# Describing eleven whole and twenty partial state copies as strided rows of 2 KB

## The chip, the cores and the metric

The kernel runs on one core of one Trainium2 chip. The metric is the device time of one execution in microseconds (us), lower being better. The work is shared by TensorE (PE in the rows), VectorE (DVE), ScalarE (ACT), GpSimd (POOL) and SyncE (SP), and data moves on 16 DMA engines. DMAs issued by SyncE go through queue q1 of the profile, those issued by GpSimd through q0.

## The reference, cut to what matters

One step of a hybrid decoder layer is computed for a prompt of 512 positions and for 8 running sequences of 4 new positions each. Every running sequence has 2048 past positions in a paged cache (for the stick-breaking heads) and a state of the last 2048 keys and values (for the dilated-window heads).

```python
k_past = jnp.take(cache_k_sb, page_table, axis=0).reshape(DB, past_len, H_SB, HEAD_DIM)
v_past = jnp.take(cache_v_sb, page_table, axis=0).reshape(DB, past_len, H_SB, HEAD_DIM)
o_sb_s = sb_sample(qa_s, ka_s, va_s, k_past, v_past, sb_logit_bias)
kc = jnp.concatenate([state_k_win, kd_s], axis=1)
vc = jnp.concatenate([state_v_win, vd_s], axis=1)
...
return (...,
        kc[:, n_buf + T - keep_s:], vc[:, n_buf + T - keep_s:])
```

Here `n_buf` is 2048, `T` is 4 and `keep_s` is 2048. So two of the outputs are the old states, moved up by four positions, with four new rows at the end. A position is 8 heads of 64 floats, 2 KB. For each of the 8 sequences, and for keys and values, 2044 positions (4088 KB) are copied unchanged from an input in DRAM to an output in DRAM: 16 copies.

## The kernel before, in words

The kernel is written engine by engine, with a hand-made order and semaphores. Each engine runs its instructions in the order in which the program lists them. Its stages follow one another, and between the stages around the change all engines meet (`end_stage`, L254).

The stage of the projections comes first. Then comes the stage of the prompt's attention (from L550): eight heads of stick-breaking attention and eight of dilated attention, TensorE, VectorE and ScalarE working on data that lie in SBUF. In this stage SyncE loads a table of counts (L594) and the window keys of sequence 0 (L595), and GpSimd starts the first 11 of the 16 state copies, whole ones, one right after another (L600 and L601). `MOVED` is this 11.

Then comes the stage of the running sequences (from L847), over 8 sequences of 16 pages. SyncE loads, for each sequence, 16 key pages and 16 value pages (`load`, L934 to L939; 256 KB each, 128 partitions with a row of 2 KB), and the window keys and window values (`window`, L583 to L588: one DMA of 1024 KB and three of 256 KB for each). It waits for a free one of 8 key slots or 8 value slots before each load. TensorE turns a key page (L1002), multiplies it with the queries (L1013), turns window keys (L1058), weighs window values (L1089) and value pages (L1040), and makes the running sums (L1028).

GpSimd copies, for each sequence, the queries of the dilated heads (L1160) and of the pages (L1163). In the turns of sequences 1 to 5 it also issues one of the remaining five state copies each, in four pieces (L1165 to L1168); `PIECES` is this 4. A piece is issued when TensorE has scored a certain group of four pages. The window keys of the next sequence are issued by SyncE in step 1 of a sequence, the window values in step 10 (L959 to L962).

`move_state` (L568) makes one such copy or piece. Nothing in the kernel reads what it writes; only the last wait of SyncE (L2351) counts them, 16 for each DMA.

The later stages (output projection, the routing of the experts, the experts) do not use `move_state`.

Of the kernel before, what the change touches and what calls it, by code (L numbers as in the profile page):

```python
# [38 lines left out]
DB, DT = 8, 4  # L39
# [5 lines left out]
DH = H * HD  # L45
# [4 lines left out]
WIN = 2048  # L50
# [114 lines left out]
def build(nc, x_prompt, x_sample, cache_k_sb, cache_v_sb, page_table, state_k_win, state_v_win,  # L165
# [4 lines left out]
    with ExitStack() as ctx:  # L170
# [22 lines left out]
        def sem(name):  # L193
            name = AGAIN.get(name, ON_FROM.get(name, (name, 0))[0])
            if name not in made:
                made[name] = ctx.enter_context(nc.semaphore(name))
            return made[name]
# [365 lines left out]
        bias = small[:, 0:8]  # L563
        bias_ht = small[:, 8:40].rearrange("p (h t) -> p h t", h=H)

        MOVED, PIECES = 11, 4

        def move_state(pool, n, piece=0, pieces=1):  # L568
            b = n // 2
            to, frm = ((k_win_sample, state_k_win), (v_win_sample, state_v_win))[n % 2]  # L570
            size = (WIN - DT) * DH // pieces
            at = piece * size
            pool.dma_start(to[b].rearrange("w h d -> (w h d)")[at:at + size],
                           frm[b].rearrange("w h d -> (w h d)")[DT * DH + at:DT * DH + at + size])\
                .then_inc(sem("window_moved"), 16)

        def region(kb):
# [19 lines left out]
        @part("pool")  # L597
        def _(pool):
            pool.wait_ge(sem("counts_in"), 2 * 16)
            for n in range(MOVED):  # L600
                move_state(pool, n)  # L601
            pool.wait_ge(sem("v_sb_out"), 2 * 16)
            pool.wait_ge(sem("v_dil_out"), (1 + DB) * 16)
# [552 lines left out]
        @part("pool")  # L1156
        def _(pool):
            for b in range(DB):
                pool.wait_ge(sem("dw_scores"), b + 1)
                pool.tensor_copy(q_b, q_wide[:, :, b:b + 1, :].rearrange("p c o n -> p (c o) n"))\  # L1160
                    .then_inc(sem("q_b_ready"), 1)
                pool.wait_ge(sem("quad_scored"), QUADS * b + 2)
                pool.tensor_copy(q_page.rearrange("p (h t) -> p h t", h=H), q_s["sb"][:, :, b * DT:(b + 1) * DT])\  # L1163
                    .then_inc(sem("q_page_ready"), 1)
                if 1 <= b <= 2 * DB - MOVED:  # L1165
                    for piece in range(PIECES):
                        pool.wait_ge(sem("quad_scored"), QUADS * b + piece + 2)
                        move_state(pool, MOVED + b - 1, piece, PIECES)  # L1168
# [1235 lines left out]
```

## Time and profile before

| | |
|---|---|
| median of three runs | 2394.16 us (2392.17 to 2395.36) |
| the profiled execution's own time | 2397.96 us |
| its span, first to last instruction | 2396.1 us |
| busy in the span: PE, DVE, ACT, POOL | 90%, 61%, 37%, 16% |
| mean granted TensorE clock | 0.944 of full speed |
| moved by the DMA engines | 568.64 MB, mean 237 GB/s |
| the sixteen state copies among it | 11 of 4088 KB, 20 of 1022 KB |

The profile comes from one execution. Times in its rows count from the first instruction of the span. A row of a timeline gives start, duration, engine, line of the kernel, operation and tiles, and in brackets how long the engine had been idle and what ended that. For a DMA issued by GpSimd or SyncE the duration is that of the issuing instruction, not of the transfer. In the rows on DMA queues a packet is one record of a DMA engine, and the share is the time of these records over that of 16 engines. Each DMA also leaves records of 4 bytes, which raise its semaphore.

### The profile page before, as it was taken

The numbers are of one execution on the slowest core, as the hardware profiler recorded it, in microseconds if no ns is written. First come the engines' busy times: TensorE is split into PE (matmuls) and PEld (weight loads), VectorE is DVE, ScalarE is ACT, GpSimd is POOL, SyncE is SP. The second block draws the span as 40 slices with busy tenths as digits, with TensorE's granted clock in tenths as the row PEclk, the third lists the DMA queues.
The fourth block names the chain that finished last, engine by engine and source line by source line (L and its number), as shares of the span: only waits on it lengthen the run. The fifth ranks groups of instructions, "written<-read, shape, count | busy, mean of one in ns | idle before, by whom it ended". The sixth has DMA issues, their size and how long they took to land.

```text
span 2396.1 us, 38221 instructions
## 1 busy us (share of the span) xinstructions
PE 2155.5 (90%) x13433; PEld 1770.8 (74%) x13433; DVE 1458.1 (61%) x3054; ACT 882.5 (37%) x1327; POOL 392.2 (16%) x393
## 2 busy tenths in 40 slices
PE   7998986667677889998999789999999999999996
PEld 7997774434443359955768679989999989989985
DVE  4252332222222247689989577777877777777777
ACT  3224644433333122233646423333333333333332
POOL 0011000000000000000000243333333333333320
PEclk9999987878788899999999999999999999999998
DMA  4226986888888311133446789999999999999982
GB/s 134 90 91 211 333 293 206 299 292 297 290 290 297 99 35 54 36 101 99 166 164 252 286 322 324 314 316 306 315 312 305 312 314 315 318 313 316 313 290 73
DMA packets 224542, 568.64 MB, mean 237 GB/s; under 512 B 18305, under 2 KB 96802, under 8 KB 221762
## 3 DMA queue, kind: packets, MB, share of 16 engines
q1 hardware_dynamic: 175186, 328.19, 41.4%
q0 software_dynamic: 49264, 239.23, 28.2%
q8 instruction: 57, 0.93, 0.2%
q14 instruction: 35, 0.29, 0.0%
HBM read 528.68 MB, written 105.12 MB: 265 GB/s over the span
## 4 chain that ended last, share of the span: by engine, by line
PE 73%; SPq 8%; DVE 8%; DMA 4%; issue 3%; ACT 3%; POOL 0%; DVEq 0%; ACTq 0%
PE psum L2103 21%; PE psum L2094 16%; PE psum L406 7%; PE psum L1598 5%; PE psum L1877 5%; PE psum L2084 3%; SPq L938 3%; SPq L936 3%; PE psum L1900 3%; PE psum L1458 2%; DMA sample<-in_cache_v_sb_dram 1%; SPq L587 1%; DVE gate_table L1826 1%; PE psum L738 1%; PE psum L726 1%
## 5 line engine op out<-in xcount | busy, mean ns | idle before, releaser
L2103 PE MATMUL psum<-expert_parts 128*128 128x512 f32 x2304 | 552.4, 396 | 0.8 <-DVE expert_parts L2222 0.8
L2103 PEld LDWEIGHTS psum<-expert_parts 128*128 128x128 f32 x2304 | 428.5, 189 | 87.7 <-DVE expert_parts L2222 1.8
L2094 PE MATMUL psum<-h_parts,expert_parts 128*128 128x384 f32 x2304 | 444.1, 341 | 2.9 <-DVE expert_parts L2217 1.5
L2094 PEld LDWEIGHTS psum<-h_parts,expert_parts 128*128 128x128 f32 x2304 | 402.8, 189 | 10.8 <-issue 1.8
L2164 ACT ACTIVATE expert_parts<-peer 128x1024 fp32r<-128x1024 f32 x128 | 135.8, 1061 | 360.0 <-PE psum L2103 332.6
L2217 DVE TENSOR_TENSOR expert_parts<-psum,expert_parts 128x512 fp32r<-128x512 f32 x192 | 132.7, 691 | 147.9 <-ACT expert_parts L2158 147.9
L2260 DVE SCALAR_TENSOR_TENSOR kept<-experts,kept 128x1024 f32<-128x1024 f32 x160 | 204.8, 1280 | 9.4 <-DMA experts<-in_peer_v_dram,kept 4.1
L2069 POOL DMA_INDIRECT experts<-in_peer_v_dram,kept x160 | 181.5, 1134 | 70.1 <-issue 47.5
L1877 PE MATMUL psum<-h_whole,gate_table 128*128 128x384 f32 x512 | 181.4, 499 | 10.5 <-ACT gate_table L1929 10.5
L406 PE MATMUL psum<-projection_parts 128*128 128x256 f32 (+1 forms) x1440 | 173.4, 282 | 3.8 <-DVE projection_parts L512 3.8
L406 PEld LDWEIGHTS psum<-projection_parts 128*128 128x128 f32 (+1 forms) x1440 | 169.5, 174 | 5.9 <-issue 3.9
L2158 ACT ACTIVATE expert_parts<-psum 128x512 fp32r<-128x512 f32 x192 | 114.8, 598 | 151.8 <-PE psum L2084 145.2
L2222 DVE TENSOR_TENSOR expert_parts<-peer,expert_parts 128x1024 fp32r<-128x1024 f32 x128 | 155.7, 1217 | 0.0
L2064 POOL DMA_INDIRECT experts<-in_peer_u_dram,kept x96 | 96.1, 1001 | 326.3 <-DVE experts L2244 191.7
L1877 PEld LDWEIGHTS psum<-h_whole,gate_table 128*128 128x128 f32 x512 | 94.2, 194 | 67.5 <-issue 18.2
L2064 POOL DMA_INDIRECT peer<-in_peer_u_dram,kept x62 | 79.7, 1285 | 364.0 <-DVE peer L2244 358.7
L2084 PE MATMUL psum<-kept,peer 128*128 128x128 f32 x768 | 116.6, 275 | 17.2 <-DVE expert_parts L2217 16.7
L1204 ACT ACTIVATE sample<-psum 128x512 f32<-128x512 f32 x128 | 75.3, 595 | 143.3 <-PE psum L1002 143.3
L2244 DVE SCALAR_TENSOR_TENSOR experts<-experts,kept 128x1024 f32<-128x1024 f32 x96 | 116.4, 1217 | 0.0
L2084 PEld LDWEIGHTS psum<-kept,peer 128*128 128x128 f32 x768 | 96.2, 141 | 24.8 <-DVE expert_parts L2217 17.9
L1002 PE MATMUL psum<-kept,sample 128*128 128x128 f32 x512 | 92.4, 309 | 24.5 <-DMA sample<-in_cache_k_sb_dram 15.1
L1002 PEld LDWEIGHTS psum<-kept,sample 128*128 128x128 f32 x512 | 62.7, 155 | 69.6 <-issue 37.4
(283 smaller groups left out, 2896.9 us busy)
## 6 DMA issues: line engine op xcount, KB each, us to landing
peer<-in_peer_v_dram SPq DMA_DIRECT2D x128, 512.0 KB, 5.2
peer<-in_peer_u_dram SPq DMA_DIRECT2D x96, 512.0 KB, 5.5
sample<-in_cache_k_sb_dram SPq DMA_DIRECT2D x128, 256.0 KB, 4.5
sample<-in_cache_v_sb_dram SPq DMA_DIRECT2D x128, 256.0 KB, 3.0
gates_dram<-gate_table SPq DMA_DIRECT2D x12, 2048.0 KB, 7.1
experts<-gates_dram SPq DMA_DIRECT2D x32, 768.0 KB, 6.7
out_dram<-in_state_k_win_dram POOLq DMA_DIRECT2D x6, 4088.0 KB, 82.0
out_dram<-in_state_v_win_dram POOLq DMA_DIRECT2D x5, 4088.0 KB, 82.1
```

Of the source, the lines that this page charges most:

```text
L406: last = pe.matmul(bank(u % 4)[0:r, 0:WC], lhsT=x_r[:, x, k, t * P:t * P + r], rhs=w_in_r[g % 2][:, y, k, :], start=(n == 1), stop=(n == 3 ...
L1002: last = pe.transpose(bank(j % 2)[:, pair * P:(pair + 1) * P], k_page[j % K_SLOTS][:, pair * P:(pair + 1) * P], ident)
L1877: last = pe.matmul(bank(6)[:, 0:ND], lhsT=early_t[e % 2][:, k, :], rhs=h1_f[:, k, :], start=(k == 0), stop=(k == KD - 1))
L2064: pool.indirect_dma_start(out=u_rows[p], out_offset=None, in_=peer_u, in_offset=index(q, p))\
L2069: pool.indirect_dma_start(out=v_rows[p], out_offset=None, in_=peer_v, in_offset=index(q - 1, p))\
L2084: last = pe.transpose(bank(7)[:, k % 4 * P:(k % 4 + 1) * P], u_sb[s][:, k * P:(k + 1) * P], ident)
L2094: last = pe.matmul(bank(6)[:, 0:ND], lhsT=u_t[s][:, a, k, :], rhs=h1_r[:, b, k, 0:ND], start=(k == 0 and n == 0), stop=(k == KD - 1 and n ...
L2103: last = pe.matmul(bank(2 * t + half), lhsT=weight[s][:, a, t * P:(t + 1) * P], rhs=v_r[s][:, b, half * 512:(half + 1) * 512], start=(firs ...
L2164: act.activation(v_r[s][:, 0, :], v_sb[s], ACT.Copy).then_inc(sem("v_high"), 1)
L2217: dve.tensor_tensor(u_t[s][:, 1, ks, :], bank(7).rearrange("p (k j) -> p k j", k=4), u_t[s][:, 0, ks, :], ALU.subtract).then_inc(sem("u_lo ...
L2222: dve.tensor_tensor(v_r[s][:, 1, :], v_sb[s], v_r[s][:, 0, :], ALU.subtract).then_inc(sem("v_low"), 1)
L2260: dve.scalar_tensor_tensor(y, v_rows[p], dots_act[:, p:p + 1], y, ALU.mult, ALU.add).then_inc(sem("added"), 1)
```

## The change

`move_state` describes the same bytes in another way. Before, a copy or a piece is one run of elements. After, it is a list of rows of 2 KB (one position each), and the list is taken in a stride: row number `a * G + g`, with `a` from 0 to 72, and `g` from 0 to `G - 1`, is taken with `g` as the outermost index and `a` as the second. For a whole copy of 2044 rows `G` is 28, for a piece of 511 rows `G` is 7. Number, order and place of the DMAs, their waits and their semaphore stay.

```diff
-        MOVED, PIECES = 11, 4
+        MOVED, PIECES, STRIDE = 11, 4, 73
 
         def move_state(pool, n, piece=0, pieces=1):
             b = n // 2
             to, frm = ((k_win_sample, state_k_win), (v_win_sample, state_v_win))[n % 2]
-            size = (WIN - DT) * DH // pieces
+            size = (WIN - DT) // pieces
             at = piece * size
-            pool.dma_start(to[b].rearrange("w h d -> (w h d)")[at:at + size],
-                           frm[b].rearrange("w h d -> (w h d)")[DT * DH + at:DT * DH + at + size])\
+            pool.dma_start(to[b].rearrange("w h d -> w (h d)")[at:at + size, :].rearrange("(a g) c -> g a c", a=STRIDE),
+                           frm[b].rearrange("w h d -> w (h d)")[DT + at:DT + at + size, :].rearrange("(a g) c -> g a c", a=STRIDE))\
                 .then_inc(sem("window_moved"), 16)
```

## Rows read from the trace of the kernel before

**Rows 1.** The page: the span, and the shares of the chain that ended last.
```profile
span 2396.1 us, 38221 instructions
...
PE 73%; SPq 8%; DVE 8%; DMA 4%; issue 3%; ACT 3%; POOL 0%; DVEq 0%; ACTq 0%
```

**Rows 2.** Stretches: us, then busy PE, PEld, DVE, ACT, POOL, then PEclk, DMA share, GB/s.
```profile
214.00:348.00 134.00, 122.20 (x691) 95.33 (x690) 53.06 (x109) 87.75 (x126) 2.45 (x6) 0.93 1.01 344
352.00:367.00 15.00, 11.39 (x59) 10.81 (x58) 0.85 (x2) 4.42 (x8) 0.00 (x0) 0.64 0.03 13
417.00:468.00 51.00, 36.09 (x381) 21.61 (x377) 11.47 (x32) 20.21 (x33) 2.62 (x7) 0.83 0.87 288
...
688.00:734.00 46.00, 34.02 (x370) 19.49 (x374) 11.88 (x35) 19.56 (x32) 0.29 (x1) 0.90 0.83 264
```

**Rows 3.** GpSimd in order of time up to 400 us: start, us, instruction, idle before.
```profile
80.97 0.95 POOL L338 DMA_DIRECT2D out_dram<-kept  x1 [80.53 <-ACT kept L459]
81.92 0.58 POOL L340 DMA_DIRECT2D out_dram<-kept  x1
...
211.01 0.54 POOL L573 DMA_DIRECT2D out_dram<-in_state_k_win_dram  x1 [2.85 <-DMA prompt_attention<-in_count_prompt_dram]
```

**Rows 4.** GpSimd in order of time, 365 to 830 us, the same columns.
```profile
417.35 0.21 POOL L1163 COPY sample<-attention 128x32 f32<-128x32 f32 x1 [21.75 <-PE psum L1013]
...
432.75 0.49 POOL L573 DMA_DIRECT2D out_dram<-in_state_v_win_dram  x1 [14.66 <-PE psum L1013]
439.40 0.49 POOL L573 DMA_DIRECT2D out_dram<-in_state_v_win_dram  x1 [6.16 <-PE psum L1013]
454.64 0.49 POOL L573 DMA_DIRECT2D out_dram<-in_state_v_win_dram  x1 [14.76 <-PE psum L1013]
455.12 0.30 POOL L1160 COPY sample<-attention 128x128 f32<-128x128 f32 x1
...
687.67 0.21 POOL L1163 COPY sample<-attention 128x32 f32<-128x32 f32 x1 [12.51 <-PE psum L1013]
...
734.40 0.21 POOL L1163 COPY sample<-attention 128x32 f32<-128x32 f32 x1 [41.88 <-PE psum L1013]
```

**Rows 5.** Waits of TensorE from 417 to 688: us in total, times, longest.
```profile
PE psum L1058 <- DMA w_out_sb<-in_state_k_win_dram: 31.1, 5, 7.8
PE psum L1040 <- DMA sample<-in_cache_v_sb_dram: 21.4, 13, 3.6
...
PE psum L1002 <- DMA sample<-in_cache_k_sb_dram: 9.2, 5, 2.6
```

**Rows 6.** Waits of TensorE from 688 to 734, the same columns.
```profile
PE psum L1040 <- DMA sample<-in_cache_v_sb_dram: 6.0, 7, 1.5
...
PE psum L1058 <- DMA w_out_sb<-in_state_k_win_dram: 1.2, 1, 1.2
```

**Rows 7.** DMA queues from 418 to 688: packets, MB, share of 16 engines.
```profile
q1 hardware_dynamic: 31732, 58.65, 68.0%
q0 software_dynamic: 640, 20.93, 19.9%
```

**Rows 8.** DMA queues from 688 to 734, the same columns.
```profile
q1 hardware_dynamic: 6572, 12.15, 83.5%
```

**Rows 9.** DMA queues from 300 to 340, the same columns.
```profile
q0 software_dynamic: 256, 13.28, 99.0%
```

**Rows 10.** DMA queues from 80 to 90, the same columns.
```profile
q0 software_dynamic: 304, 1.11, 37.5%
```

**Rows 11.** DMA issues of the whole span: count, size of one, us to landing.
```profile
out_dram<-in_state_v_win_dram POOLq DMA_DIRECT2D x12, 1022.0 KB, 6.5
...
w_out_sb<-in_state_k_win_dram SPq DMA_DIRECT2D x21, 256.0 KB, 8.0
...
prompt_attention<-in_state_k_win_dram SPq DMA_DIRECT2D x3, 256.0 KB, 53.9
```

**Rows 12.** SyncE in order of time, 425 to 485: start, us, instruction.
```profile
433.42 4.99 SPq L587 DMA_DIRECT2D w_out_sb<-in_state_k_win_dram  x3
```

## The prediction

> **What bounds the kernel now.** I read the chain first: TensorE holds 73% of the 2396.1 us, and transfers with SyncE's queue 12% [rows 1]. The state copies are on no chain themselves; they matter only through what they keep waiting. So I looked for the stretches in which they run. There are two.
>
> The eleven whole copies are issued from 211.0 us on, 0.5 us each [rows 3]. From 214 to 348 the DMA engines are full (share 1.01, 344 GB/s), and TensorE is busy for 122 of 134 us [rows 2]: the attention of the prompt needs nothing from DRAM then. From 352 to 367 the DMA share is 0.03, while TensorE still ends its stage [rows 2]. The whole copies are thus hidden, with some 15 us to spare.
>
> The twenty pieces run beside the pages. The copies of the queries mark the turns of the sequences: 417.35 to 687.67 are the five turns with pieces, 687.67 to 734.40 is one without [rows 4]. That is 270.32 / 5 = 54.1 us against 46.7 us, so four pieces lengthen a turn by 7.3 us. In both kinds the DMA share is 0.83 to 0.87, while TensorE is busy 36 of 51 and 34 of 46 us [rows 2]: transfers are the bound here. The waits say which ones. For window keys TensorE waits 31.1 / 5 = 6.2 us a turn with pieces and 1.2 without; for value and key pages it waits (21.4 + 9.2) / 5 = 6.1 against 6.0 [rows 5, 6]. So 5.0 of the 7.3 us are window keys, and the place shows why: the second and third piece are issued at 432.75 and 439.40 [rows 4], and the window keys at 433.42 [rows 12], between them. The other 2.3 us show in no wait for a DMA; TensorE's granted clock is 0.83 in a turn with pieces and 0.90 in the one without [rows 2].
>
> **What a piece costs an engine now.** In 418 to 688 the twenty pieces are 640 records, 32 for each: sixteen packets of data, one on each engine, and sixteen of 4 bytes. They take 19.9% of 270 us on 16 engines, 860 us, or 860 / 320 = 2.69 us for one packet of 65.4 KB [rows 7]. So each piece holds every engine once, for 2.69 us. Two pieces hold it 5.4 us, of which the window keys show 5.0; the first and fourth hold it another 5.4 us, of which 0 (waits) to 2.3 us (turn) are seen.
>
> **What changes, part by part.** The count of the DMAs, their order and their waits stay. Three things change.
>
> First, the issue. GpSimd now describes 511 rows for a piece and 2044 for a whole copy. The nearest row is the store of 512 rows at 80.97, 0.95 us, against 0.58 us for the one of 32 rows behind it [rows 3]: 0.4 us for 480 rows. A piece gains 0.4 us and a whole copy 1.6 us, 18 us for the eleven, more if the descriptions have to wait for room. Eighteen us end at 235 us, and GpSimd has nothing else to do until the stage ends near 367 [rows 2], so I count 0. Behind the fourth piece the copy of the dilated queries (455.12) moves by 0.4 us [rows 4]; I count 0, and 2 us for five turns if it were on the path.
>
> Second, the whole copies. Two prices of a 2 KB row are at hand: 2.69 us for 65.4 KB is 84 ns for 2 KB; a page row in the turn without pieces takes 83.5% of 46 us on 16 engines, 615 us, over 12.15 MB / 2048 B = 5930 rows, 104 ns [rows 8]. Eleven copies are 22484 rows, 1405 for each of 16 engines, 118 to 146 us; on 14 engines 1606 each, 135 to 167 us. They took 134 us before, at 99.0% of 640 us for 13.28 MB, or 98 ns for 2 KB [rows 9]. From 214 that ends between 332 and 381. Up to 367 nothing waits. I count 0, with 5 us at the worst end, where the first pages would share the engines.
>
> Third, the pieces. The outermost index of a piece has seven values, 73 rows each. The store of 512 rows moved 1.11 MB with its neighbour in 304 records, 32 of which belong to the semaphores: 4 KB a record, two rows of one partition, which lie apart in DRAM [rows 10]. So a DMA engine walks the second index within one value of the outer one. I therefore take it that one value of the outermost index stays on one engine. Then a piece runs on seven engines, and holds each of these for 73 rows at 84 to 104 ns, 6.1 to 7.6 us, where it held all for 2.69. If the rows were dealt to all 16, each would carry 32 rows, 2.7 to 3.3 us, nearly as now. The trace has no copy whose outermost index has seven values, so these are the two ends.
>
> The Trainium skill speaks against the change here: "DMA: Bandwidth & Descriptors", in the section on why a DMA increments its semaphore by 16, says that a DMA runs on the largest number of engines up to 16 that divides the slowest dimension of both sides, which would be 7 for a piece and 14 for a whole copy, and that GpSimd's DMAs take consecutive engines from a cursor that moves on. No run here shows it. By that rule the sum is the one of the forecast.
>
> A page and a window need all 16 engines, so they come at the pace of the slowest. If the second and the third piece fall on different engines, the window keys pay 6.1 to 7.6 us in place of 5.4: 0.7 to 2.2 us a turn. If both fall on the same engines they pay 12.2 to 15.2: 6.8 to 9.8 us. The first and the fourth piece hold 3.4 to 4.9 us more each, of which 0 to 2.3 / 5.4 = 0.43 is seen: 0 to 4.2 us a turn. For five turns: 3.5 to 32 us on different engines, 34 to 70 us on the same. Nothing is freed elsewhere: the bytes are the same. I take +20 us, from the first of these, since an engine that a piece does not hold runs ahead meanwhile and has that lead when the next piece holds it. The profiled execution gives 2397.96 + 20 = 2418 us; it lies 3.8 us above the median, so the median should be 2394.2 + 20 = 2414 us.
>
> **The rivals.** A: even hold. The rows are dealt to all 16 engines, or the leads hide the unevenness, or the description is merged back into long runs (then the copy leaves 16 packets a piece as before). Each engine is held for 2.7 us; the time is 2394, give or take 4. For it: waits for pages hardly feel the pieces today [rows 5, 6].
>
> B: faster. Now a packet of 65.4 KB stands whole in front of the window keys. In the prompt's stage three loads of 256 KB took 53.9 us beside the whole copies, against 8.0 us later [rows 11]: their rows got through about one for each long packet. With short packets the keys alternate with the pieces, and a piece can finish behind them, when engines have time. If half of the 5.0 us goes, that is 12 us, 2382; if all goes, 25 us, 2369. It decides on whether the keys' 56 rows an engine (1792 KB / 2 KB / 16) pass before the piece's. At one packet for one packet, with two rows in the piece's, 56 rows of keys let 73 rows of the piece through and nothing is won; it needs 32 rows an engine or better odds for the keys.
>
> C: much slower. Pieces fall on the same engines, or a row from DRAM to DRAM costs more than a page row: 34 to 70 us, 2428 to 2464. At 150 ns a row the whole copies would end near 425 us and share the engines with the first turn as well.
>
> **How the numbers follow.** The forecast (uneven hold on different engines, +4 to +32) gets 0.47, A 0.20, B 0.17, C 0.16. About 0.2%, 5 us, is what a measurement of this kernel tells from no change. Faster 0.17, same 0.20, slower 0.63. The range leaves out the far half of B (below 2386) and of C (above 2450).
>
> **What would show it.** In the profile after: queue q0 in the pieces' turns with records of 2 or 4 KB instead of 65 KB (right if some 5100 to 10200 records of data stand for 320); pieces landing in 9 to 15 us where it was 6.5 [rows 11]; the three early window loads landing far sooner than 53.9 us; turns of 55 to 60 us with more waiting for window keys; whole copies that still end before 367. If pieces land in about 6 us with short records, the hold is even and A or B is right. If the turns shorten and the wait for window keys falls, B is right. If the whole copies run past 367 us, rows are dearer than I take them, and C is right.

## The result: faster by 1%, not slower

The changed kernel takes 2372.47 us (median of four runs, 2366.38 to 2375.51), the kernel before 2394.76 us beside it. The ratio is 0.9901, with a 95% interval of 0.9874 to 0.9929: 22 us faster. The prediction was 2414 us.

The profiled execution of after took 2375.51 us, 22.4 us less than that of before (2397.96). The times of the queries' copies divide it:

| | before | after | difference |
|---|---|---|---|
| start of the sequences' stage (first L1163) | 369.42 us | 380.83 us | +11.4 |
| turn of sequence 0 | 47.93 | 48.14 | +0.2 |
| five turns with pieces, each | 54.06 | 48.27 | 5 x -5.8 = -29.0 |
| the turn of sequence 6, without pieces | 46.73 | 43.33 | -3.4 |
| all that follows | | | -1.6 |

So the change costs where I counted nothing, and gains where I expected the loss. The turn of sequence 6 can't be read alone: between its two marks SyncE issues 41 DMAs before and 37 after. Over the six turns from sequence 1 on it issues 237 in both kernels, and these six are 317.1 us before and 284.7 after.

The page of after, span and shares of the chain (answers to [rows 1]):

```profile
span 2373.7 us, 38221 instructions
...
PE 70%; DVE 7%; issue 7%; SPq 7%; DMA 4%; POOLq 3%; ACT 2%; POOL 1%; DVEq 0%; ACTq 0%
```

"issue" has grown from 3% to 7%, and POOLq is new on the chain. The timeline of GpSimd after shows what they are (answers to [rows 3, 4]):

```profile
211.53 1.30 POOL L573 DMA_DIRECT2D out_dram<-in_state_k_win_dram  x1 [2.81 <-DMA prompt_attention<-in_count_prompt_dram]
...
217.67 1.22 POOL L573 DMA_DIRECT2D out_dram<-in_state_v_win_dram  x1
302.56 1.21 POOL L573 DMA_DIRECT2D out_dram<-in_state_k_win_dram  x1 [83.67 <-issue]
...
307.39 1.21 POOL L573 DMA_DIRECT2D out_dram<-in_state_k_win_dram  x1
...
380.83 0.22 POOL L1163 COPY sample<-attention 128x32 f32<-128x32 f32 x1
...
429.22 0.89 POOL L573 DMA_DIRECT2D out_dram<-in_state_v_win_dram  x1
444.63 0.88 POOL L573 DMA_DIRECT2D out_dram<-in_state_v_win_dram  x1 [14.52 <-PE psum L1013]
```

Six whole copies are issued at 1.2 us each. Then GpSimd stands for 83.7 us, and the other five follow from 302.56 us on. The DMA engines' busy share from 285 to 303, in 40 slices, tells when the six are done:

```profile
DMA  9899989754432222232222222222222222100000
```

A long tail on few engines, then nothing (the last packet of the six ends at 301.5 us), and only then the seventh copy. The chain of after shows the price, with start, us and what:

```profile
304.51 72.40 POOLq L260
```

L260 lies in `end_stage`: GpSimd drains there until 376.9 us, and the next stage begins 11.4 us later than before. The drain lasts until its copies have landed, in both kernels: the last packet ends at 359.2 us before and 376.2 after, the drain at 360.9 and 376.9. The instruction before (count, ns, start):

```profile
L260 POOLq DRAIN  x1: 145406/145406/145406, 215.5 to 215.5; - x1
```

In 352 to 367, empty before at a share of 0.03 [rows 2], the engines are now at 0.87. The stretches of after (columns as in [rows 2]):

```profile
285.00:303.00 18.00, 14.85 (x69) 11.19 (x69) 3.75 (x11) 3.70 (x6) 0.44 (x1) 0.81 0.38 143
352.00:367.00 15.00, 10.25 (x52) 9.85 (x52) 0.46 (x2) 4.45 (x8) 0.00 (x0) 0.68 0.87 297
429.00:476.00 47.00, 34.60 (x369) 20.82 (x373) 11.48 (x32) 19.86 (x32) 4.03 (x6) 0.85 0.94 327
670.33:713.66 43.33, 34.90 (x386) 20.21 (x378) 12.01 (x35) 19.85 (x33) 0.51 (x3) 0.85 0.82 259
```

In a turn with pieces the DMA share is 0.94, where it was 0.87. TensorE's waits in the five turns of after (answers to [rows 5]), and the two DMA queues (answers to [rows 7]):

```profile
PE psum L1040 <- DMA sample<-in_cache_v_sb_dram: 28.7, 19, 4.3
...
PE psum L1058 <- DMA w_out_sb<-in_state_k_win_dram: 5.3, 3, 1.8
PE psum L1002 <- DMA sample<-in_cache_k_sb_dram: 4.1, 5, 1.0
```

```profile
q1 hardware_dynamic: 32151, 59.42, 71.8%
q0 software_dynamic: 12160, 20.98, 24.4%
```

The wait for window keys is gone but for 5.3 us, that for value pages is 7 us longer. The three waits for DMAs together fall from 61.7 to 38.1 us; another 7.4 of the 29.0 us lie in TensorE's busy time, 186.4 us before and 179.0 after, at a granted clock of 0.80 and 0.86. Queue q0 has 12160 records for the same 20.9 MB. In the trace each piece leaves 7 x 37 packets of data (36 of 4 KB, two rows each, and one of 2 KB), 324 records of 8 bytes (9 x 36), and 25 of 4 bytes: 20 x 608 = 12160. The records don't name their engine; seven odd packets a piece, one for each list of 73 rows, say that a piece runs on seven engines, as I took it, and as the Trainium skill has it ("DMA: Bandwidth & Descriptors", section on why a DMA increments its semaphore by 16). The pieces land later than before (answers to [rows 11]):

```profile
out_dram<-in_state_v_win_dram POOLq DMA_DIRECT2D x12, 1022.0 KB, 12.5
```

What got shorter is seen on SyncE. Its page loads in the five turns, before and after: operation, count, ns of the issuing instruction (shortest, median, longest).

```profile
L938 SPq DMA_DIRECT2D sample<-in_cache_v_sb_dram x80: 337/338/2662, 420.5 to 682.7; - x80
...
L938 SPq DMA_DIRECT2D sample<-in_cache_k_sb_dram x78: 332/338/3047, 417.3 to 687.7; - x78
```

```profile
L938 SPq DMA_DIRECT2D sample<-in_cache_k_sb_dram x80: 332/338/347, 430.9 to 669.6; - x80
...
L938 SPq DMA_DIRECT2D sample<-in_cache_v_sb_dram x80: 337/338/342, 432.1 to 660.6; - x80
```

Beside pieces in packets of 65 KB, an instruction of SyncE that issues a page load could stand for 3.05 us; beside short packets none takes over 0.35 us (one for a window up to 1.81). Added up over the five turns, SyncE's 196 issuing instructions take 119.1 us before, and its 200 take 79.0 us after. That is 40 us, more than the whole gain of these turns. In the five turns of before they take 46.9 us more than if each were as short as the shortest of its kind; 42.7 of these lie in instructions during which a packet of a piece is under way, though such packets are under way for only 31% of the time.

From issue to landing, most loads got slower and not faster. The DMAs in the five turns, before and then after: count, size of one, median us to landing.

```profile
sample<-in_cache_v_sb_dram SPq DMA_DIRECT2D x80, 256.0 KB, 3.0
sample<-in_cache_k_sb_dram SPq DMA_DIRECT2D x78, 256.0 KB, 5.6
...
w_out_sb<-in_state_k_win_dram SPq DMA_DIRECT2D x5, 1024.0 KB, 8.3
...
w_out_sb<-in_state_k_win_dram SPq DMA_DIRECT2D x15, 256.0 KB, 8.2
```

```profile
sample<-in_cache_k_sb_dram SPq DMA_DIRECT2D x80, 256.0 KB, 7.9
sample<-in_cache_v_sb_dram SPq DMA_DIRECT2D x80, 256.0 KB, 6.5
...
w_out_sb<-in_state_k_win_dram SPq DMA_DIRECT2D x5, 1024.0 KB, 5.8
...
w_out_sb<-in_state_k_win_dram SPq DMA_DIRECT2D x15, 256.0 KB, 6.4
```

Only the window keys land sooner. The pages, 160 of some 200 loads, take longer, and yet the turns are shorter: the pages are issued sooner.

### The profile page after: what moved, and what is told of

Read it like the earlier page. It is cut to its first block, busy times and chain, and to the rows that moved or that the text cites. A ratio compares the mean times of both kernels' runs of the same rounds, so it can differ in the third digit from the quotient of the medians.

```text
span 2373.7 us, 38221 instructions
## 1 busy us (share of the span) xinstructions
PE 2148.4 (91%) x13433; PEld 1765.4 (74%) x13433; DVE 1459.2 (61%) x3054; ACT 881.9 (37%) x1327; POOL 408.3 (17%) x393
## 4 chain that ended last, share of the span: by engine, by line
PE 70%; DVE 7%; issue 7%; SPq 7%; DMA 4%; POOLq 3%; ACT 2%; POOL 1%; DVEq 0%; ACTq 0%
PE psum L2103 21%; PE psum L2094 17%; PE psum L406 7%; PE psum L1598 5%; PE psum L1877 5%; PE psum L2084 3%; POOLq L260 3%; PE psum L1900 3%; SPq L936 3%; SPq L938 2%; PE psum L1458 2%; DMA sample<-in_cache_v_sb_dram 2%; DVE gate_table L1826 1%; PE psum L1002 1%; DMA sample<-in_cache_k_sb_dram 1%
## 5 line engine op out<-in xcount | busy, mean ns | idle before, releaser
L2069 POOL DMA_INDIRECT experts<-in_peer_v_dram,kept x160 | 182.5, 1141 | 70.1 <-issue 47.5
L2084 PE MATMUL psum<-kept,peer 128*128 128x128 f32 x768 | 115.9, 274 | 16.0 <-DVE expert_parts L2217 15.5
L2084 PEld LDWEIGHTS psum<-kept,peer 128*128 128x128 f32 x768 | 95.7, 141 | 23.6 <-DVE expert_parts L2217 16.7
```

The source lines that it names most:

```text
L2069: pool.indirect_dma_start(out=v_rows[p], out_offset=None, in_=peer_v, in_offset=index(q - 1, p))\
L2084: last = pe.transpose(bank(7)[:, k % 4 * P:(k % 4 + 1) * P], u_sb[s][:, k * P:(k + 1) * P], ident)
```

## The theory, and a rival

Theory: in these turns SyncE's own time is the bound. Its timeline of after (start, us of issuing, DMAs) shows the pace:

```profile
441.94 0.34 SPq L938 DMA_DIRECT2D sample<-in_cache_k_sb_dram  x1
442.56 0.39 SPq L584 DMA_DIRECT2D w_out_sb<-in_state_k_win_dram  x1
443.14 2.12 SPq L587 DMA_DIRECT2D w_out_sb<-in_state_k_win_dram  x3
...
454.21 1.56 SPq L938 DMA_DIRECT2D sample<-in_cache_v_sb_dram  x2
456.68 0.34 SPq L938 DMA_DIRECT2D sample<-in_cache_k_sb_dram  x1
457.91 1.56 SPq L938 DMA_DIRECT2D sample<-in_cache_v_sb_dram  x2
460.36 0.34 SPq L938 DMA_DIRECT2D sample<-in_cache_k_sb_dram  x1
```

Three page loads come every 3.69 us, 1.23 us for one: SyncE loads the page's number into a register, works out the address, and issues. A window adds 3.0 us (442.28 to 445.26). A turn's 32 pages and two windows make 32 x 1.23 + 2 x 3.0 = 45.4 us, and SyncE can't run through a turn in less. In the five turns of before it has 2.4 us of gaps over 0.15 us among 270.3 us. For TensorE, and so for its clock, it waits only once, for 0.6 us:

```profile
SPq L938 <- PE psum L1002: 0.6, 1, 0.6
```

So what its issuing instructions stand still should go one to one into the turn. In the trace of before a pair of page loads, 1.56 us above, once takes this:

```profile
456.08 3.89 SPq L938 DMA_DIRECT2D sample<-in_cache_v_sb_dram  x2
```

Rival: the transfers set the turn, SyncE is only held up along with the engines, and what helps is that window keys share an engine packet by packet (rival B of the prediction).

## The experiments

The table has all of them: the median, its ratio to the kernel before on the same chip, one of the five turns, SyncE's issuing in the five turns (the sum over its single issuing instructions in the trace), its gaps over 0.15 us, and what 2 KB of a state copy take of an engine in them (packets of data alone). From turn to ns, a row tells of one execution. It lay up to 9 us off the median: 2403.8 us in whole_long_on_14, 2388.5 in six_in_rows, 2363.6 in values_from_pool.

| kernel | us | ratio (95%) | turn us | issuing us | gaps us | ns for 2 KB |
|---|---|---|---|---|---|---|
| before | 2394.8 | 1 | 54.1 | 119.1 | 2.4 | 83.9 |
| after | 2372.5 | 0.9901 (0.9874 to 0.9929) | 48.3 | 79.0 | 9.2 | 85.8 |
| pieces_in_rows | 2363.3 | 0.9867 (0.9847 to 0.9887) | 48.3 | 77.2 | 11.9 | 86.4 |
| whole_in_rows | 2406.2 | 1.0051 (1.0032 to 1.007) | 53.8 | 118.8 | 2.7 | 85.1 |
| whole_long_on_14 | 2394.3 | 1.0001 (0.9986 to 1.0015) | 54.9 | 123.2 | 3.4 | 85.5 |
| six_in_rows | 2395.9 | 1.0017 (1.0003 to 1.0031) | 53.3 | 115.7 | 2.8 | 83.1 |
| pieces_long_on_7 | 2370.9 | 0.9909 (0.9891 to 0.9927) | 49.9 | 91.1 | 6.2 | 83.5 |
| pieces_on_16 | 2395.7 | 1.0009 (0.9998 to 1.0021) | 54.7 | 87.8 | 33.0 | 125.3 |
| pieces_on_16_rows | 2351.9 | 0.9831 (0.9814 to 0.9849) | 45.9 | 77.4 | 3.5 | 84.4 |
| pieces_unaligned_7 | 2363.6 | 0.9875 (0.9852 to 0.9897) | 47.8 | 79.2 | 9.4 | 84.8 |
| rows_off_by_4_bytes | 2358.7 | 0.986 (0.9832 to 0.9888) | 47.5 | 77.1 | 7.8 | 106.1 |
| runs_8k_on_16 | 2352.0 | 0.9831 (0.9804 to 0.9858) | 46.5 | 79.8 | 3.3 | 84.5 |
| runs_32k_on_16 | 2373.7 | 0.9916 (0.9893 to 0.9938) | 51.3 | 104.2 | 2.6 | 82.9 |
| no_pieces | 2349.6 | 0.9827 (0.9807 to 0.9846) | 45.6 | 76.3 | 1.8 | |
| no_pieces_sync_busy | 2412.5 | 1.0079 (1.005 to 1.0107) | 54.2 | 76.0 | 1.7 | |
| pieces_moved | 2373.1 | 0.9928 (0.9905 to 0.9952) | 50.2 | 98.6 | 3.3 | 83.0 |
| values_from_pool | 2358.2 | 0.9852 (0.9826 to 0.9877) | 48.4 | 66.6 | 24.6 | 84.3 |

One sum holds through all of them. Take SyncE's issuing and its gaps off the six turns from sequence 1 on, and 176 to 181 us are left, its work with registers (233 us in no_pieces_sync_busy, which adds to just that). Before: 317.1 us are 134.6 of issuing, 2.7 of gaps and 179.8; after: 284.7 are 93.0, 11.1 and 180.6. So the kernels' turns differ by what SyncE's issuing takes and by the gaps in which it waits.

### Each half of the change alone

The pieces alone, and the whole copies alone, in rows; the other kind stays one run of elements, as before:

```diff
+            if pieces == 1:
...
+            else:
+                pool.dma_start(to[b].rearrange("w h d -> (w h d)")[at:at + size].rearrange("(a g c) -> g a c", g=7, c=512),
...
```

```diff
+            if pieces == 1:
+                pool.dma_start(to[b].rearrange("w h d -> (w h d)")[at:at + size].rearrange("(a g c) -> g a c", g=28, c=512),
...
+            else:
...
```

> The eleven whole copies are described as before (one run of elements), the twenty pieces as after (rows of 2 KB, seven values of the outermost index). The theory that the change is two opposite effects (the pieces gain 5.8 us in each of five turns, and the whole copies lose 11.4 us because GpSimd stops for room after six of them and reaches the end of the stage late): the stage of the sequences starts near 368 us as before, the turns take 48 us, and the time is some 2394 - 33 = 2361 us, below both kernels. The rival, that the whole copies in rows are part of the gain (they bring the turns into another order): turns near 54 us and a time near 2394 us.

> The opposite half: whole copies in rows, pieces as before. The theory of two opposite effects: GpSimd stands still for some 84 us after the sixth copy, the stage of the sequences starts near 380 us, the turns stay at 54 us, and the time is 2394 + 11 = 2405 us. The rival (the gain comes from the whole copies): 2383 us or less.

By the medians against before on the same chip (2392.83 us), the pieces alone are worth -29.5 us, the whole copies alone +13.4 us. The sum, -16.1 us, is 6 us from the change's own -22.3; the intervals of the three, 4 to 7 us to either side, can hold that. With the whole copies alone GpSimd again stands for 80.6 us behind the sixth, and the stage of the sequences starts at 377.57 us in place of 369.42. With the pieces alone it starts at 367.29.

### Why the whole copies cost: room, or engines?

Whole copies on 14 engines as in the change, but in runs of 37 KB, so with few descriptions (`c=9344`); and only the first six of them in rows of 2 KB. Both cuts are shown against whole_in_rows.

```diff
-  "(a g c) -> g a c", g=28, c=512
+  "(a g c) -> g a c", g=28, c=9344
```

```diff
-            if pieces == 1:
+            if pieces == 1 and n < 6:
```

> The whole copies in the order of the change (28 values of the outermost index, so 14 engines), but in four runs of 37.4 KB for each value; the pieces as before. Theory that the whole copies lose because 146 descriptions an engine fill the room for six copies and GpSimd then stands still: with 8 an engine it doesn't, the stage of the sequences starts near 367 us, 2394 us. Theory that 14 engines in place of 16 are what makes them late: the copies end near 370 us, the stage starts near 376 us, 2403 us.

> Six of the eleven whole copies in rows (28 values of the outermost index, as in the change), the other five and the pieces as before. Theory that the room for descriptions makes the whole copies late (147 an engine, six copies fit, the seventh has to wait until all six have landed): now GpSimd issues all eleven at once, the stage of the sequences starts near 367 us, 2394 us. Theory that rows on 14 engines are themselves slower: the stage starts 5 us later or more, 2399 us or more.

Neither costs more than 0.2%, and in neither does GpSimd stand still; the stage of the sequences starts at 370.08 and 367.53 us. In six_in_rows it goes on at once behind the sixth:

```profile
217.47 1.22 POOL L574 DMA_DIRECT2D out_dram<-in_state_v_win_dram  x1
218.69 0.57 POOL L578 DMA_DIRECT2D out_dram<-in_state_k_win_dram  x1
```

### Why the pieces gain: which engines, which packets?

In all of these the whole copies stay as before, and the pieces are dealt out in another way than in pieces_in_rows: to seven engines in runs of 37 KB (pieces_long_on_7), to 16 engines in runs of 2044 bytes (pieces_on_16), and to seven engines in runs of 2336 bytes (pieces_unaligned_7):

```diff
-  "(a g c) -> g a c", g=7, c=512
+  "(a g c) -> g a c", g=7, c=9344
```

```diff
-  "(a g c) -> g a c", g=7, c=512
+  "(a g c) -> g a c", g=16, c=511
```

```diff
-  "(a g c) -> g a c", g=7, c=512
+  "(a g c) -> g a c", g=7, c=584
```

The fourth, pieces_on_16_rows, cuts a state into pieces of 512, 512, 512 and 508 rows, so that whole rows of 2048 bytes can go to 16 engines; the last twelve rows are a DMA of their own.

```diff
+            at = 512 * piece
+            for rows in ((512,) if piece < 3 else (496, 12)):
+                g = 16 if rows > 16 else rows
+                pool.dma_start(to[b].rearrange("w h d -> w (h d)")[at:at + rows, :].rearrange("(a g) c -> g a c", g=g),
...
+                at += rows
```

> Whole copies as before; the pieces on seven engines, but in long packets: 7 values of the outermost index, four runs of 37.4 KB each. Theory of the packet length: on the seven engines each row of a page or window waits for a packet of some 1.5 us, four times over, so the waits for window keys come back, and turns take 54 us or more, 2394 us or more. Theory of the number of engines: turns near 48 us, 2361 us.

> Whole copies as before; the pieces in short packets too, but on all 16 engines: 16 values of the outermost index, 32 runs of 2044 bytes each. Theory that the length of a packet is what matters (a page or window row waits for one packet of the copy, 2.7 us or 0.16 us): turns as with rows on seven engines, 48 us or a little less since the hold is even, 2361 us or a little less. Theory that the number of engines matters (a piece that holds only seven leaves nine free): turns near 54 us as before, about 2394 us.

> As the kernel with short runs of 2044 bytes on 16 engines, but with whole rows of 2 KB: a state in three pieces of 512 rows (16 values of the outermost index, 32 rows each) and one of 496 rows with a rest of 12 rows in a DMA of its own. There a run of 2044 bytes cost 125 ns where a row on seven engines cost 92 ns. Theory that these runs were dear because they don't lie on whole rows, and that packet length is what counts (SyncE stands still while an engine's queue is held by a long packet: one issue took up to 3.0 us before, at most 0.37 us after): some 95 ns a row, turns near 48 us, 2361 to 2366 us. Theory that the number of engines counts, and that short packets on all 16 at once are dear in themselves: 110 ns or more a row, turns of 53 us or more, 2385 to 2396 us.

> Whole copies as before; the pieces on seven engines in 64 runs of 2336 bytes each, which begin at odd places within rows. Theory that runs off the rows are dear: clearly more than 2336 / 2048 x 92 = 105 ns a run, 130 ns or more, and a time between 2368 and 2390 us. Theory that only the number of engines counts: 105 ns a run, and the time of the rows of 2 KB on seven engines, 2363 us.

pieces_long_on_7 fits neither of its theories: with packets of 37 KB a turn takes 49.9 us, where the one on length had 54 or more and the one on engines 48. SyncE's issuing, 91.1 us, is less than with packets of 32 KB on 16 engines (104.2 us, below). So it counts too how many engines a long packet holds. pieces_unaligned_7 came out as its second theory had it, 2363.6 us.

Rows on 16 engines are, with the runs of 8 KB below, the best kernel of the study, and better than either theory had them: 2351.9 us, 11.4 us less than the same rows on seven engines (pieces_in_rows). That is what seven engines in place of sixteen cost, 2.4 us a turn. It is 2 us above the kernel that makes no pieces at all.

The surprise is pieces_on_16: as even, with runs four bytes shorter, and no gain. Its time is what the theory of the engines' number asked for, but pieces_on_16_rows, on as many engines, takes that reason away. The price of 2 KB is 125 ns in place of 84, the DMA share 0.99, and SyncE has 33 us of gaps; so there the transfers, and not SyncE, are the bound. Queue q0 in the five turns of pieces_on_16, then of pieces_on_16_rows:

```profile
q0 software_dynamic: 3837, 20.91, 29.3%
```

```profile
q0 software_dynamic: 5600, 20.93, 23.6%
```

The same bytes take 29.3% of 273 us against 23.6% of 230. Whether it is the length or the start of the runs was asked by moving rows of 2048 bytes by four bytes (the bytes left over go in three small DMAs):

```diff
-            at = 512 * piece
+            at = 512 * DH * piece + 1
```

> The pieces dealt to all 16 engines in rows of 2048 bytes, as in the kernel with 2351.9 us and turns of 45.95 us, but every row starts 4 bytes off the start of a position; the bytes left over at both ends go in three more small transfers for each state. It asks why runs of 2044 bytes on 16 engines cost 125 ns for 2 KB where rows of 2048 cost 84. Theory 1 (what costs is a start that is not on a multiple of 64 bytes): 115 to 130 ns a row, turns of 51 to 55 us, 2380 to 2396 us. Theory 2 (what costs is the odd length, that cuts each run into more accesses): 83 to 90 ns, turns of 45.5 to 47.5 us, 2350 to 2360 us.

The answer is between the two: 106 ns, half of the rise. The DMA share reaches 1.01 in these turns, and they are 1.5 us longer. Runs of 2336 bytes (73 x 32, so that they start on multiples of 32 bytes, and on seven engines) also start off a position, yet cost 84.8 ns for 2 KB. So a start off a position was not dear as such; a start four bytes off was, and runs of 2044 bytes, most of which start off a multiple of 32 too, more. Starts between these, and the length alone, were not measured.

### Packets of which length hold SyncE up?

The same even pieces as in pieces_on_16_rows, in runs of 8 KB (`run` is 4) and of 32 KB (16); only the last piece of a state is cut in another place:

```diff
-  rearrange("(a g) c -> g a c", g=g)
+  rearrange("(a g r) c -> g a (r c)", g=g, r=run)
```

> As the pieces in rows of 2 KB on 16 engines, but in runs of 8 KB (four rows; the last piece 448 rows and 60 in a DMA of its own). Theory that a packet's length decides through SyncE (its issuing instruction stands still while a long packet holds an engine: 119 us of issuing in the five turns before, 77 with packets of 4 KB, the turn without pieces needing 76): some 78 to 82 us of issuing, turns of 46 to 47 us, 2352 to 2360 us. Theory that any packet above the size of the pages' own costs the full price: turns of 52 us or more, 2380 us or more.

> The same in runs of 32 KB (16 rows; the last piece 480 rows in runs of 30 KB and 28 rows in a DMA of its own). Theory that the packet's length decides through SyncE: two packets of 1.3 us each hold every engine, nearly as one of 2.7 us does: 100 to 115 us of issuing in the five turns, turns of 51 to 54 us, 2375 to 2394 us. Theory that alternating at all is enough, whatever the length: 46 us, 2352 us.

With 4, 8, 32 and 65 KB in a packet (two rows of 2 KB go in one), SyncE's issuing takes 77.4, 79.8, 104.2 and 119.1 us, and a turn 45.9, 46.5, 51.3 and 54.1 us. Against no_pieces (76.3 us, five turns of 227.9 us) the issuing is longer by 1.1, 3.5, 27.9 and 42.8 us, and the five turns by 1.8, 4.5, 28.6 and 42.4 us. They agree within 1 us, as the first theory has it. Over all of this the price of 2 KB lies between 82.9 and 84.5 ns: the engines' load is the same.

### Is SyncE's time the bound, or a companion?

Leaving out the five copies that are made in pieces gives the floor. To that, sixteen more loads of a register in each turn (no transfer is added):

```diff
-                if 1 <= b <= 2 * DB - MOVED:
-                    for piece in range(PIECES):
-                        pool.wait_ge(sem("quad_scored"), QUADS * b + piece + 2)
-                        move_state(pool, MOVED + b - 1, piece, PIECES)
```

```diff
+                    if before and s in (0, 1, 2, ROWS_AT):
+                        for i in range(4):
+                            sp.value_load(pages_sb[0:1, i:i + 1], min_val=0, max_val=N_POOL - 1)
```

> Leaves the five copies in pieces out (their positions of the two output states are not written); whole copies as before. It prices the pieces: turns of 43 to 47 us, of which before's pieces add some 8 to 11 us a turn and rows on seven engines some 5. Time 2394 - 5 x 10 = 2344 us if the turn without pieces takes 44 us, as the sixth one does beside rows on seven engines, 2358 us if 46.7 us as the sixth one of the kernel before.

> Leaves out the five copies that are made in pieces, and gives SyncE sixteen more loads of a register in each turn of a sequence (four each in steps 0, 1, 2 and 10), so it is compared with the kernel that only leaves the copies out (2349.6 us, turns of 45.6 us). No byte more is moved; only SyncE is busier, by some 8 us a turn at 0.5 us for a load of a register with its comparisons. Theory 1 (SyncE's own time sets the turns of the sequences): turns of 52 to 55 us, all eight of them, 2395 to 2420 us. Theory 2 (SyncE is only held up together with the DMA engines, and the transfers set the turns): turns within 2 us of 45.6, 2350 to 2365 us.

The turns grow from 45.6 to 54.2 us, as long as those of before, without one byte of a piece. The window keys are late again. The five turns of no_pieces_sync_busy, the waits and the stretch:

```profile
PE psum L1043 <- DMA sample<-in_cache_v_sb_dram: 35.6, 33, 2.6
PE psum L1061 <- DMA w_out_sb<-in_state_k_win_dram: 22.4, 5, 5.8
```

```profile
415.70:686.69 270.99, 187.72 (x1889) 107.15 (x1889) 59.53 (x172) 99.68 (x161) 2.52 (x11) 0.81 0.70 218
```

The DMA engines are at 0.70 only. Pages and window keys still land as soon as in no_pieces (median us after their issue: key pages 3.0 for 3.5, value pages 2.9 for 3.0, window keys 5.5 and 5.6 for 5.7 and 5.8). So SyncE's time alone makes such a turn, and it shows in TensorE as waits for DMAs. This is a kernel without pieces. That it is so in before too follows from two things: SyncE has hardly more gaps there (2.4 us for 1.7), and the same bytes at the same price for the engines cost 2 us in short packets. The rival, that transfers set the turns of before, explains neither.

Then the two pairs of pieces were moved off the window keys (all other work as before), by the group of pages that each waits for:

```diff
-                        pool.wait_ge(sem("quad_scored"), QUADS * b + piece + 2)
+                        pool.wait_ge(sem("quad_scored"), QUADS * b + (2, 2, 5, 5)[piece])
```

> Long runs as before, but of the four pieces of a turn the second is issued with the first and the third with the fourth, away from the window keys. Theory that before's loss is SyncE standing still, whatever load it is issuing then: its issuing stays near 119 us in the five turns, TensorE's waits move from window keys to pages, and the time stays within 5 us of 2394 us. Theory that the loss is that a piece lies in front of the window keys just when they are due: the wait for window keys falls from 31 us to 6 us and the time by 15 to 25 us, to 2370 to 2380 us.

Here the theory that I held fell in its figures: it had the issuing stay near 119 us and the time within 5 us of 2394. It took 2373 us, and the rival's figures came true (2370 to 2380 us, and a wait for window keys of 8.7 us where it had 6). TensorE's waits in the five turns:

```profile
PE psum L1040 <- DMA sample<-in_cache_v_sb_dram: 37.8, 9, 8.4
PE psum L1002 <- DMA sample<-in_cache_k_sb_dram: 12.1, 2, 6.6
PE psum L1058 <- DMA w_out_sb<-in_state_k_win_dram: 8.7, 5, 2.4
```

The wait for window keys fell by 22 us, those for value and key pages rose by 19, which the theory had and the rival had not: the waits for DMAs fell by only 3 us in all. The five turns gained 19.3 us all the same, which is what SyncE's issuing gained (20.5). On TensorE most of that shows as busy time, 175.3 us for 186.4, at a granted clock of 0.84 for 0.80. Some 12 us of SyncE's gain lie in the window keys' own loads (24.3 to 12.0 us). Whether two long packets right behind each other hold SyncE up less than two apart, or whether it matters that they stand away from the window loads, was not told apart. So the bound stands; what I had wrong is that a packet holds SyncE up alike whatever it issues then.

Last, issuing was taken off SyncE, in the best kernel: GpSimd issues all window values, those of the next sequence behind the third piece.

```diff
-                    if s == ROWS_AT and more(b):
-                        window_values(b + 1)
...
+                    if piece == 2 and b < DB - 1:
+                        pool.wait_ge(sem("dw_out"), b + 2)
+                        window(pool, b + 1, 1, vw, "vw_in")
```

> The pieces dealt to all 16 engines in rows (2351.9 us, turns of 45.95 us), and the window values of each sequence issued by GpSimd behind the third piece, where SyncE issued them in step 10; the bytes are the same. SyncE has four transfers less to issue a turn, 1.5 to 3 us of its time. Theory 1 (SyncE's own time sets the turns): turns 1.5 to 3 us shorter, 43 to 44.5 us, 2332 to 2342 us, if GpSimd's descriptions come in time. Theory 2 (the transfers set the turns): turns within 0.7 us of 45.95, 2347 to 2357 us. Slower than that if GpSimd has to wait for room and its window values come late, which would show as TensorE waiting at the weighing of window values.

It doesn't help, and neither theory's figures came true: 2358 us, turns of 48.4 us (this execution took 2363.6). SyncE issues 10.8 us less in the five turns, and now waits 24.8 us of them for a free slot, where pieces_on_16_rows has 1.7. SyncE's waits, then TensorE's, in the five turns:

```profile
SPq L946 <- PE psum L1007: 24.8, 14, 3.1
```

```profile
PE psum L1045 <- DMA sample<-in_cache_v_sb_dram: 31.1, 23, 4.3
```

It waits for TensorE to free a key slot, and TensorE waits for value pages, 31.1 us where pieces_on_16_rows has 17.7. The window values themselves don't keep it waiting. The value pages land 5.8 us after their issue (median), where it was 4.4, though the DMA share is lower, 0.93 for 0.97. The window values now come right behind the third piece; that this order delays the pages is likely, but not shown. So SyncE is the bound only as long as what it issues lands in time.

## Why the prediction was wrong, point by point

- **What bounds the kernel.** I read a DMA share of 0.87, TensorE's waits for DMAs and the long wait for window keys as "transfers are the bound here". This is the step that failed: in these turns SyncE's own time is the bound. A share of 0.87 is not full, and a wait for a DMA does not say whether the transfer is slow or issued late. The row that tells it stood in my own list: three DMAs that SyncE takes 4.99 us to issue [rows 12], where the same three take 2.12 us after. I used that row for its start time only.
- **"Nothing is freed elsewhere: the bytes are the same."** This is the sentence that gave the sum its sign. Freed were 40.1 us of SyncE's issuing (119.1 to 79.0). The five turns gained 29.0 of them; 6.8 us went into gaps of SyncE's (2.4 to 9.2), as in the other kernels with pieces on seven engines (6.2 to 11.9), where rows on 16 have 3.5. The other 4.3 us went with four more DMAs that SyncE issues between the marks (200 for 196). Over six turns, with as many loads in both, 41.6 us of issuing were freed, 8.4 went into gaps, and 32.4 were gained.
- **"The other 2.3 us show in no wait for a DMA".** I set a lower granted clock beside them. SyncE hardly waits for TensorE (0.6 us), so the clock did not set these turns. Its issuing does: 23.8 us in one of the five turns, 15.5 in the turn of sequence 6, more than the whole 7.3 us.
- **The uneven hold.** The mechanism is there: seven engines, 5180 packets of data where I had 5100 to 10200, and pieces that land in 12.5 us where it was 6.5 [rows 11]. Rows on seven engines cost 11.4 us more than on sixteen. I took +20 us, in a range of +4 to +32. The size was off by half, but even a right one would have left the sign wrong.
- **Rival A.** The hold was not even, and A's time was no better founded than mine: where rows are dealt evenly (pieces_on_16_rows), the kernel takes 2352 us and not 2394.
- **Rival B.** Its sign and its size are right (12 to 25 us, 2382 to 2369 us), and so are its signs: the turns shorten, the wait for window keys falls, and the three early window loads land in 11.8 us where it was 53.9 [rows 11]. What it says of the window keys is there too: they land in 5.8 and 6.4 us, where it was 8.3 and 8.2. But that is not what sets the turns. The pages land later than before, and in the two fastest kernels with pieces (pieces_on_16_rows and runs_8k_on_16) the window keys' loads of 256 KB land in 7.9 and 8.4 us, as late as before (the one of 1024 KB in 6.1 and 6.4). What shortened the turns is that no long packet holds up SyncE's issuing any more, which B did not price.
- **The whole copies.** I counted 0, with 5 us at the worst end, and the price of the descriptions was near (1.2 us each, I had 2.1). But they had to wait for room, and that moved the next stage by 8.2 us (whole_in_rows) and 11.4 us (after). I named it in a clause and did not price it. The "15 us to spare" was wrong too: GpSimd's drain ends at 360.9 us, 2 us behind the last packet, and ScalarE's, the last of the others, at 365.5, so it is some 5 us. And late copies cost by that drain, which holds up the end of the stage (the next one begins 3.9 us behind it, as it does behind ScalarE's before), and not by sharing engines with the first pages.
- **GpSimd's issue of a piece** took 0.88 us for 0.49, as I took it, and no run shows a cost for it.
- **The price of a row.** 84 to 86 ns for 2 KB from DRAM to DRAM, at the lower of my two ends; rival C has no ground. The sign that I named for it did come, whole copies that run past 367 us (to 376.2), but from the wait for room.

## What to carry to other kernels

When an engine waits for a DMA, ask first when that DMA was issued, and add up what the issuing engine does in the stretch. If it has no gaps, its time bounds the stretch, even at a DMA share of 0.70 as in no_pieces_sync_busy. A long copy beside short loads can cost the issuer of the loads its time: cut to packets of 4 or 8 KB, dealt to all 16 engines, in runs of whole positions, it cost 2 us here where it had cost 44. But count the descriptions too: the whole copies, which were hidden anyway, gained nothing by being cut, and lost what their issuer waited for room.

## What the runs showed of the hardware that I had not expected

- An issuing instruction of SyncE that takes 0.34 us stands up to 3.05 us beside packets of 65 KB from another queue. What it waits for inside is not shown. The Trainium skill ("DMA: Bandwidth & Descriptors", section on issuing engines not being separate DMA queues) calls the time of initiating a DMA usually small beside the DMA itself. For one page load that is so here: 0.34 us beside 3.0 to 7.9 us to landing. But the loads overlap and their issuing does not: it took 119.1 of 270.3 us before, and with SyncE's register work it set the turns.
- GpSimd takes six copies of 2044 rows on 14 engines and stands for 84 us at the seventh, until the six have landed (301.5 us; the seventh begins at 302.6).
- GpSimd's drain at the end of a stage lasts until its copies have landed: it ended 0.7 us behind their last packet after, 1.7 us before.
- A DMA of GpSimd's on seven engines leaves, beside its 16 records of 4 bytes for the semaphore, 324 of 8 bytes and nine of 4. That is nine for each of the 37 packets that one of the seven carries, 8 bytes where the packet has two rows and 4 where it has one. It suits the nine other engines, though the records don't name theirs.
- Rows that start four bytes off cost 106 ns in place of 84, runs of 2044 bytes 125 ns.
